# A hybrid decoder step: the branch gates' projection, its transposes and the position sums move in among the third branch's key and value units

## The edit

The gates' product (`gn`) stands behind the third branch's first unit, and its transposes (`trg`) and the position sums (`pos`) behind the second; before, all three ended the list. The plan of slabs follows: the gates' slab is now sixth and the third branch's seventh. The key loads 10 to 13, which stood behind the gates' slab, now stand with the others behind the third branch's.

```diff
     plan = [("win", (C_U, 512), 1, 0)]
     plan += [("q", (p,), 8, 0) for p in (1, 0)]
-    plan += [("win", (C_KV + KVW * c, 512), 1, 0) for c in range(3)]
+    plan += [("win", (C_KV + KVW * c, 512), 1, 0) for c in range(2)]
     plan += [("win", (C_GN, 3 * NH), 1, 0)]
+    plan += [("win", (C_KV + KVW * 2, 512), 1, 0)]
     plan += [("cmp", (NB, 0), 4, 0)]
...
             prev = (c, m)
+            if prev == (2, 0):
+                rest.append(("gemm", ("win", (C_GN, 3 * NH)), 0, 3 * NH, ("gn",)))
+            if prev == (2, 1):
+                rest += [("trg",), ("pos",)]
     rest.append(("tr", *prev))
-    rest.append(("gemm", ("win", (C_GN, 3 * NH)), 0, 3 * NH, ("gn",)))
-    rest += [("pos",), ("trg",)]
     return head, rest
...
                     if arg[0] == C_KV + 2 * KVW:
                         key_loads(4, 5, 6)
                         compression_weights()
-                        key_loads(7, 8, 9)
-                    if arg[0] == C_GN:
-                        key_loads(10, 11, 12, 13)
+                        key_loads(7, 8, 9, 10, 11, 12, 13)
```

## The computation

```python
def split_proj(h, w_in):                       # h: 520 tokens x 1024
    z = jnp.einsum('btd,de->bte', h, w_in)
    q, kv, gn, u, gm = jnp.split(z, SPLITS, axis=-1)
    kv = kv.reshape(b, t, 3, 2, N_KV, HEAD_DIM)    # 3 branches, 512 columns each
    gn = gn.reshape(b, t, N_KV, HPG, 3)            # branch gates, 48 columns
    ...
def compress(k, pe, w1, w2):
    ch = k[:, : nch * CMP_STRIDE].reshape(b, nch, CMP_STRIDE, N_KV, HEAD_DIM)
    first = jnp.einsum('bnsgd,sdh->bngh', ch, w1[:CMP_STRIDE])
    second = jnp.einsum('bnsgd,sdh->bngh', ch, w1[CMP_STRIDE:])
    pos = jnp.einsum('sd,sdh->h', pe, w1)          # position sums
    pre = first[:, :-1] + second[:, 1:] + pos
    return jnp.einsum('bngh,hd->bngd', jax.nn.gelu(pre), w2)

def nsa_attend(q, gates, ...):
    ...                                            # compressed, selected, window branch
    s = jnp.einsum('bqghd,bqgksd->bqghks', q, k_g) * scale   # selected blocks of the cache
    ...
    g = jax.nn.sigmoid(gates)
    return g[..., 0:1] * o_cmp + g[..., 1:2] * o_slc + g[..., 2:3] * o_win
```

## Where the time went without the edit

| | us |
|---|---|
| median of 3 runs | 1249.03 (1245.86 to 1252.98) |
| the profiled execution | 1245.46, its span 1243.7 |
| TensorE busy | 1199.6 (96%) |
| VectorE busy | 825.6 (66%) |
| ScalarE busy | 306.9 (25%) |
| GpSimd busy | 338.1 (27%) |

### One profiled run, no edit

How to read it: one execution, slowest core, us unless ns; L and a number is a source line. 1 busy time by engine, 2 the same in 40 slices (tenths; PEclk the granted TensorE clock), 3 DMA queues, 4 the chain that set the end, 5 groups by cost and what they waited for, 6 DMA issues and landing times.

```text
span 1243.7 us, 19475 instructions
## 1 busy us (share of the span) xinstructions
PE 1199.6 (96%) x7266; PEld 985.3 (79%) x7266; DVE 825.6 (66%) x1376; ACT 306.9 (25%) x729; POOL 338.1 (27%) x404
## 2 busy tenths in 40 slices
PE   6999999999998899999999999999999999999997
PEld 5889877688886565656788888888888888888886
DVE  6999432368888787878664566686754655566555
ACT  6484211110012665655111111040000000000002
POOL 5952344232110222222121111001111114423540
PEclk9999999999999999999999999999999999999999
DMA  9343566587675345345552223421112311321101
GB/s 249 95 138 107 186 166 186 165 315 256 243 265 187 117 119 171 98 135 185 238 150 52 90 98 113 176 84 69 68 68 89 115 68 68 108 96 68 69 1 69
DMA packets 122093, 166.03 MB, mean 133 GB/s; under 512 B 36448, under 2 KB 90528, under 8 KB 117648
## 3 DMA queue, kind: packets, MB, share of 16 engines
q1 hardware_dynamic: 103408, 104.72, 27.0%
q0 software_dynamic: 8080, 50.58, 11.3%
q10 hardware_dynamic: 10512, 9.49, 2.3%
HBM read 159.29 MB, written 13.84 MB: 139 GB/s over the span
## 4 chain that ended last, share of the span: by engine, by line
PE 88%; DVE 6%; ACT 2%; POOL 2%; issue 1%; DMA 1%; SPq 0%; ACTq 0%; DVEq 0%
PE PS L2644 48%; PE PS L2179 14%; PE PS L2374 9%; PE PS L2156 4%; PE PS L2491 2%; PE PS L2522 2%; DVE small L1846 2%; POOL R L708 2%; PE PS L2325 2%; PE PS L2555 1%; DVE PS L1844 1%; DMA stream<-in_w_in 1%; PE PS L2353 1%; PE PS L2201 1%; PE PS L2309 1%
## 5 line engine op out<-in xcount | busy, mean ns | idle before, releaser
L2179 PE MATMUL PS<-hT,stream 128*128 128x260 f32 (+1 forms) x768 | 173.3, 384 | 2.5 <-ACT QO L1088 1.3
L2644 PE MATMUL PS<-R,stream 128*128 128x260 f32 x752 | 173.5, 383 | 0.0
L2179 PEld LDWEIGHTS PS<-hT,stream 128*128 128x128 f32 (+1 forms) x768 | 142.3, 187 | 33.3 <-issue 5.0
L2644 PEld LDWEIGHTS PS<-R,stream 128*128 128x128 f32 x752 | 143.0, 190 | 21.7
L2644 PE MATMUL PS<-R 128*128 128x260 f32 x592 | 135.6, 383 | 0.0
L2644 PEld LDWEIGHTS PS<-R 128*128 128x128 f32 x592 | 112.3, 190 | 17.3 <-DVE R L1898 0.4
L2374 PE MATMUL PS<-R 128*128 128x256 f32 (+1 forms) x544 | 117.1, 375 | 0.8 <-ACT small L1113 0.5
L2644 PE MATMUL PS<-R,QO 128*128 128x260 f32 x496 | 113.8, 383 | 1.4 <-DVE QO L1898 1.4
L2374 PEld LDWEIGHTS PS<-R 128*128 128x128 f32 x544 | 99.9, 190 | 15.1 <-issue 1.7
L1986 DVE TENSOR_TENSOR R<-PS,R 128x260 f32<-128x260 f32 x100 | 42.4, 426 | 100.6 <-PE PS L2644 99.5
L2644 PEld LDWEIGHTS PS<-R,QO 128*128 128x128 f32 x496 | 93.9, 190 | 16.6 <-DVE QO L1898 2.2
(11 more groups left out here) (454 smaller groups left out, 1856.5 us busy)
## 6 DMA issues: line engine op xcount, KB each, us to landing
stream<-in_cache_kv_slc SPq DMA_DIRECT2D x128, 128.0 KB, 2.1
stream<-in_w_mlp_up SPq DMA_DIRECT2D x8, 2048.0 KB, 8.7
stream<-in_w_mlp_down SPq DMA_DIRECT2D x8, 2048.0 KB, 8.2
stream<-in_w_in SPq DMA_DIRECT2D x4, 2048.0 KB, 9.6
stream<-in_state_kv_win SPq DMA_DIRECT2D x16, 512.0 KB, 6.4
stream<-in_w_in SPq DMA_DIRECT2D x8, 1024.0 KB, 7.3
out_kv_win_sample<-in_state_kv_win POOLq DMA_DIRECT2D x1, 8176.0 KB, 43.9
R<-in_cache_kv_slc SPq DMA_DIRECT2D x56, 128.0 KB, 3.0
```

The costliest lines, as they stand in the source:

```text
L2179: ins = M(pair(u)[0:w, hf, 0:HALF], lhs[k], rhs[k][:, HALF * hf:HALF * hf + HALF], start=(k == 0), stop=(k == n - 1))
L2644: ins = M(product_of(w, i)[:, c0:c1], lhs[:, k, :], rhs[:, k, c0:c1], start=(k == 0), stop=(k == nk - 1))
```

## Timing with the edit

New time over old: 1.0217, so slower.

| | us |
|---|---|
| median of 9 runs of the changed kernel | 1275.33 (1272.03 to 1277.1) |
| median of 10 runs of the kernel before | 1246.41 (1245.43 to 1252.98) |
| ratio | 1.0217, 95% interval 1.0198 to 1.0236 |
| the profiled execution after | 1277.07, its span 1275.3 |
| TensorE busy after | 1210.9 (95%) |

What follows compares the result with a forecast made beforehand. TensorE was taken to bound the kernel, busy 96% of the span. Sum: 1249 base + 24 late key scores + 1 uncovered transposes + 1 clock = 1275 us, 8 times in 10 between 1267 and 1283 us.

Steps and rivals of the forecast that it cites:

- The first wait: At the scores of keys 4 and 5: TensorE stands until about 181.5 us, 14.5 us late.
- The second wait: At the scores due at 185.22 us: key 7 lands at about 206.7; about 24 us late in all, first stall included.
- A slack further down: Counter-case, after the key scores: slack takes up the delay, time about 1249 us; chance of within 0.5% was 0.04.
- The same cost in either place: Moved units in the list of projections: they cost the same work in either place.
- the uncovered transpose at the end of the list: First transposes of compression rows lose the gate unit as cover: about 1 us more.
- The clock: TensorE's granted clock: two stalls of around 10 us may cost some of it, an estimated 1 us.
- The base: Time of the kernel before, from which the forecast was counted: 1249 us.

## Review

### Why the prediction was right

**The main cause.** The change made SyncE's queue wait for one more used slab before the third branch's weights, and twelve loads of cached keys and the compression weights stand behind that load in program order. So the slab was issued at 166.73 us instead of 131.60, the keys behind it came late, and TensorE, which executes in program order too, stood 13.90 and 8.06 us at two sets of key scores. Shown from both sides: with the units left moved but the key loads put behind an earlier slab, the kernel took 1250.65 us against 1247.91 before; with the units left in place and only that wait added, it took 1276.95 us, against 1275.33 for the change itself.

**The first wait.** The prediction took the end of the unit ahead (166.5 us), added the eighth key load's issue, a landing of 3 us and a transpose of 2.3 us, and had TensorE stand until about 181.5 us. Measured: 181.05. The last step went by a partly different path: the landing of 3 us was the median over the whole kernel, and here, beside the 2 MB slab, the fourth load took 5.16 us. VectorE could begin with key 4 only at 176.50 us and transposed keys 4 and 5 back to back. With the slab loaded long before, key 5 waited for its own last page, as the prediction had it, and the scores began at 179.79 us.

**The second wait.** It moved the start of the weights 27 us, let key 7 land the same 27 us later, at 206.7 us, and took off 3.3 us of slack. Measured: key 7's transpose starts at 206.77 and the scores at 209.14, where 209 was said. That the weights' place in the queue makes this wait was shown by putting keys 7 to 9 ahead of them in the changed kernel: no second wait, and 1267.07 us.

**Nothing takes it up later.** The prediction had the delay reach the end because TensorE runs from unit to unit without a gap. The scores of keys 8 and 9 start 25.2 us late (228.60 against 203.44 us), the work ahead of the MLP 27.0 us, and the profiled span is 31.6 us longer. A slack further down was the way in which no change would have been measured; none appeared.

**The moved units.** "The same cost in either place" was right for the work and slightly wrong for the surroundings. About 1 us was put down for the uncovered transpose at the end of the list, and 0.9 was measured. With the key loads put back behind an earlier slab and the units left moved, the kernel is 0.26% slower than before (0.10 to 0.42%).

**The clock, the term that was mis-sized.** The prediction put 1 us for the granted clock. The sets of scores behind the two waits ran 1.7 and 1.3 us longer at the lower level. The 1.7 cost nothing of their own, for key 7 came when the queue brought it and the second wait was so much shorter; the 1.3 did. In the profiled execution a further 4.6 us went at the lower level ahead of the MLP, behind a wait that both kernels have. The runs of the changed kernel do not all pay alike: three with a mean granted clock of 0.987 to 0.989 took 1272.03 to 1272.99 us, four at 0.982, the profiled one among them, 1276.33 to 1277.10 us. Which stretch makes that difference is not shown, for there is one profile for each kernel. In the profile of the kernel before with the added wait the stretch ahead of the MLP lost 4.6 us as well, in that of the changed kernel with keys 7 to 9 ahead of the weights 4.9 us, and in that with neither wait 1.7 us.

**The sum.** 1275 us was forecast and 1275.33 measured; that it is so near is luck. It was counted from 1249.03 us, the first three runs of the kernel before, while ten runs have a median of 1246.41. The change forecast was 26 us and the one measured 28.9: 23.9 at the start of the second set of scores, 0.9 at the end of the list, and some 4 us that are left over, where 1 was put for the clock. That these are the lower clock is read from the profiled execution; it is not measured by itself. The base was 2.6 us too high and the clock's term about 3 us too low, and these cancel.

### What to carry to other kernels

When a load moves back in a queue, ask what else is issued behind it and who reads that first: here the moved slab itself, issued at 166.7 us, was first read at 205.7 us even in the kernel before, while the keys behind it were wanted at 167.0. With the key loads put ahead of it, it was issued only at 186.17 us, and nothing waited for it. Put loads in the queue by the time at which they are read, and keep many small loads that are read late behind the few that are read early: 36 of them held the queue for 20 us. When a list of units is reordered over a ring of slots, the count on which a load waits goes up by one for each place by which the load moves back, and what stands behind it in the queue is held with it.

### What the runs showed of the hardware

- A SyncE queue of page loads is paced by its issues: twelve loads of 128 KB, each with its address read from a table first, took 12.81 us to issue, 1.07 us each, and 36 weight loads of 1 to 64 KB took 19.4 us (180.80 to 200.2), 0.54 us each. The size hardly mattered for how long the queue was held: the load of a 2 MB slab took 0.39 us to issue, and of the weight loads those of 64 KB and those of 1 KB mostly 0.45 us alike.
- TensorE's granted clock can fall with no wait at all. With the units moved and the key loads put back behind an earlier slab, 64 one-column matmuls of the position sums ran without a gap behind work at full clock, and the product behind them took 8.97 us instead of 7.28, at a granted clock of 0.76 from 233 to 240 us. In the changed kernel the same sums at 256.45 us were followed by the same product in 7.28 us. So the same work meets the lower level in one execution and not in another, and a few microseconds of it in a single profile cannot be put down to the change.
- The 2.21 us wait ahead of the MLP is there in both kernels, followed by 1.99 us for 8 matmuls before and 3.78 us after; the shift between the two traces grows by 4.6 us there, with no new wait. In the three other kernels the same 8 matmuls behind the same wait took 3.78, 3.68 and 3.12 us, so the kernel before is the only one of five that kept its clock there.
